# RWKV-7 triangle inversion in a hybrid encoder: the transposed inverses from VectorE's 32x32 block transposition

## The chip, the cores and the metric

The kernel runs on one core of a Trainium2 chip. The metric is the device time of one execution in microseconds (us), from the kernel's first to its last work. A timed run also holds what lies around the profiled span.

Engine names in the rows: PE is TensorE's matrix products and PEld its weight loads, DVE is VectorE, ACT is ScalarE, POOL is GpSimd, SP is SyncE, which issues the loads. PSUM is the memory that TensorE writes, in eight banks; the program calls it `banks`. `arena` is the part of SBUF that holds nearly all tensors.

## What is computed

One RWKV-7 layer and one attention layer, each followed by a routed mixture of experts, on 512 tokens of width 1024 in float32. The change is in the RWKV layer's recurrence, which runs forwards and backwards over the tokens for 16 heads of width 64:

```python
def wkv7_scan(r, w, k, v, a, b, reverse):
    def step(state, inp):
        r_t, w_t, k_t, v_t, a_t, b_t = inp
        sa = jnp.einsum('bhij,bhj->bhi', state, a_t)
        state = (state * w_t[:, :, None, :] + sa[..., None] * b_t[:, :, None, :]
                 + v_t[..., None] * k_t[:, :, None, :])
        y_t = jnp.einsum('bhij,bhj->bhi', state, r_t)
        return state, y_t
```

The kernel works in chunks of 64 tokens. Inside a chunk the recurrence is a linear system with a strictly triangular 64x64 matrix L, and the kernel needs the inverse of I - L for each chunk, head and direction.

## The kernel before

The heads are worked in eight pairs (`u` is 0 to 7). A pair has 2 heads, 2 directions (`d`) and 8 chunks of 64 tokens, so 32 triangular 64x64 matrices. A tensor of one direction holds 16 of them as 128 partitions (two chunks, one in each half) by 2 heads by 4 chunk pairs by 64 columns, 128x512 in all.

**The inversion.** It doubles the size of the inverted diagonal blocks five times, at levels 0 to 4. The inverse is block diagonal with blocks of 4, 8, 16, 32 and 64 after them. POOL cuts each level's part out of the masked matrix (`take_blocks`, line 1276) and makes the first U as identity plus block (line 1285). At each level a step X multiplies the blocks by the transposed inverse `Tm`. DVE adds the identity and copies X to SBUF (line 1369). A step U multiplies X and the inverse `Um` into the new inverse, and a step T multiplies the same two the other way round into the new transposed inverse, which the next level's X needs. ACT copies T (line 1215) and U (line 1217) to SBUF. At the last level there is no T. The first `Tm` comes from products of its own, the L products (line 934), which DVE masks (line 1343).

Each step is one call of `inverse_step` (line 865): 16 products of 64x64, each an instruction pair in the trace. `st` and `mv` come from one half of the partitions and the product lands in the same or the other half. `LEVEL_PLACE` and `slots` choose for each step which blocks change halves and so which corners of the array are used.

**The order.** Every engine's queue is written out by hand and runs in order; engines wait on semaphores. A name in `order` (line 497) gives each product a bank, and its turn in that bank. PE puts other work between the steps: the next pair's k projection behind level 0, the norm product `kn` and pieces of r behind X1 and U1, more of r and the turned y (`yT`) at level 2, the products `x0` ahead of T3 and U3, the low-rank pieces `("wa", 1)` behind U3, pieces of v at level 4. In the last pair, which prepares nothing, pieces of the output projection (`part`) stand there.

DVE does the next pair's preparation between its additions on X (`prep_dve`, line 602): `cum` 0 behind X0, `kn` behind X1, `kkn` (with the reciprocal, line 612) and `rate` 0 behind X2, `ops` 0 and the finish of y behind X3, `cum` 1 and `rate` 1 behind X4. ACT takes the exponentials of `cum` (lines 590 to 593), the square of k (line 573) and the copies of the projections between its copies of T and U.

## Time and profile before

| What | us |
| --- | --- |
| median of 3 runs | 1977.38 |
| lowest and highest run | 1976.2, 1982.22 |
| span of the profiled execution | 1975.9 |
| PE busy in it | 1822.9 |
| DVE busy | 811.1 |
| ACT busy | 532.0 |
| products of `inverse_step`, PE busy | 143.7 |

The eight pairs lie between 83 and about 660 us of the span. The rest is the start, the attention layer and the two mixtures of experts, whose weights come in while the load queues are nearly full. The rows of the trace give start, duration, engine, line, operation, tiles and count; an idle time ahead of the row stands in brackets with what ended it. "issue" means that nothing which the profile shows released the engine. Products are pipelined, so the time of a group is best read from the start of the row behind it.

### The profile page before, as it was taken

Reading aid. Unit: us, or ns where it says so; the run is one execution under the profiler, and the core shown is the slowest. Engines: PE = TensorE matmul, PEld = TensorE weight load, DVE = VectorE, ACT = ScalarE, POOL = GpSimd, SP = SyncE. Lnnn points to the kernel's source line nnn. Section 1 sums busy time; section 2 is a strip of 40 time slices with the busy share of each in tenths; the row PEclk is TensorE's granted clock in tenths of the full one; section 3 lists DMA queues with packets and bytes.
Section 4 is the critical chain, followed back from the end, with each engine's and each line's share of the span. In section 5 each row is a group of like instructions: output and inputs, shape, how many; then the busy total and the mean of one; then the engine's idle time right before and its main releaser. Section 6 shows DMA issues by size and latency. Waiting matters only on the chain. (4 is left out here: it accounts for less than half of the span.)

```text
span 1975.9 us, 44949 instructions
## 1 busy us (share of the span) xinstructions
PE 1822.9 (92%) x20008; PEld 945.8 (48%) x20008; DVE 811.1 (41%) x1501; ACT 532.0 (27%) x1025; POOL 239.3 (12%) x294
## 2 busy tenths in 40 slices
PE   7899999999989959999999889899995999998987
PEld 4466666666656433333333336566643333333332
DVE  7765656566563341122222213677714211222111
ACT  3344445345333211101111112566511111010110
POOL 2203203303303210000000001211120000000000
PEclk9999999999999979999999999899997999999999
DMA  4101011011021589999999990300075999999997
GB/s 125 36 28 35 25 34 36 22 44 34 15 100 63 198 351 387 428 426 427 427 428 428 427 365 2 118 24 30 6 320 221 392 427 427 427 427 428 426 427 320
DMA packets 85002, 459.99 MB, mean 233 GB/s; under 512 B 16709, under 2 KB 49866, under 8 KB 60234
## 3 DMA queue, kind: packets, MB, share of 16 engines
q1 hardware_dynamic: 82794, 449.78, 55.8%
q0 software_dynamic: 2016, 7.34, 0.9%
q8 instruction: 159, 2.61, 0.5%
q14 instruction: 33, 0.27, 0.0%
HBM read 449.23 MB, written 7.86 MB: 231 GB/s over the span
## 5 line engine op out<-in xcount | busy, mean ns | idle before, releaser
L1798 PE MATMUL banks<-arena 128*64 128x512 f32 x3072 | 683.4, 598 | 40.7 <-DMA arena<-in_moe_w_down 28.3
L1798 PEld LDWEIGHTS banks<-arena 128*64 128x64 f32 x3072 | 219.0, 137 | 466.7 <-issue 431.2
L1915 DVE TENSOR_TENSOR arena<-arena,banks 128x512 f32<-128x512 f32 x128 | 88.0, 688 | 313.1 <-PE banks L1852 313.1
L547 PE MATMUL banks<-arena 128*128 128x512 f32 x384 | 190.2, 616 | 0.1
L875 PEld LDWEIGHTS banks<-arena 64*64 64x64 f32 x7168 | 131.0, 136 | 74.0 <-issue 62.1
L875 PE MATMUL banks<-arena 64*64 64x64 f32 x7168 | 143.7, 223 | 16.6 <-issue 15.5
L1277 POOL TENSOR_TENSOR arena<-arena 128x512 f32<-128x512 f32 x80 | 101.3, 1293 | 422.3 <-DVE arena L1334 422.3
L1865 ACT ACTIVATE arena<-banks 128x512 f32<-128x512 f32 x32 | 34.1, 1067 | 395.5 <-PE banks L1798 395.5
L1902 DVE SCALAR_TENSOR_TENSOR arena<-arena,banks 128x512 f32<-128x512 f32 x32 | 34.0, 1063 | 219.5 <-ACT arena L1865 219.5
L1852 PE MATMUL banks<-arena 128*128 128x512 f32 x256 | 113.7, 597 | 3.0 <-ACTq L1874 3.0
L1905 DVE SCALAR_TENSOR_TENSOR arena<-arena,small,banks 128x512 f32<-128x512 f32 x32 | 35.5, 1109 | 174.0 <-PE banks L1798 174.0
L1882 POOL DMA_INDIRECT arena<-out_dram,small x14 | 13.6, 971 | 769.7 <-DVEq L1893 705.0
L1369 DVE TENSOR_TENSOR arena<-banks,arena 128x512 f32<-128x512 f32 x80 | 52.4, 688 | 124.6 <-PE banks L875 124.1
L547 PEld LDWEIGHTS banks<-arena 128*128 128x128 f32 x384 | 65.4, 189 | 59.3 <-issue 51.9
L1458 PE MATMUL banks<-arena 128*128 128x512 f32 x192 | 84.6, 594 | 1.3 <-POOLq L398 1.3
L1873 ACT COPY arena<-banks 64x512 f32<-64x512 f32 x64 | 37.1, 580 | 172.0 <-PE banks L1798 171.6
L1852 PEld LDWEIGHTS banks<-arena 128*128 128x128 f32 x256 | 47.3, 190 | 59.5 <-issue 58.2
L1868 ACT COPY arena<-banks 128x512 f32<-128x512 f32 x32 | 19.5, 609 | 194.3 <-PE banks L1824 194.3
L2317 PE MATMUL banks<-arena 96*128 96x512 f32 x128 | 61.4, 626 | 1.6 <-POOLq L398 1.6
L2182 PE MATMUL banks<-arena 128*128 128x192 f32 (+1 forms) x320 | 61.7, 347 | 1.1 <-DVE arena L2085 1.1
L2357 ACT ACTIVATE arena<-banks,small 128x512 f32<-128x512 f32 x64 | 49.8, 778 | 43.1 <-DVE small L2393 23.5
L2182 PEld LDWEIGHTS banks<-arena 128*128 128x128 f32 x320 | 55.9, 190 | 11.2 <-issue 7.0
(305 smaller groups left out, 2206.8 us busy)
## 6 DMA issues: line engine op xcount, KB each, us to landing
arena<-in_moe_w_gate SPq DMA_DIRECT2D x64, 2048.0 KB, 32.3
arena<-in_moe_w_up SPq DMA_DIRECT2D x64, 2048.0 KB, 34.9
arena<-in_moe_w_down SPq DMA_DIRECT2D x60, 2048.0 KB, 38.3
out_dram<-arena SPq DMA_DIRECT2D x12, 512.0 KB, 6.9
arena<-in_x SPq DMA_DIRECT2D x8, 512.0 KB, 7.4
arena<-in_rw_wr SPq DMA_DIRECT2D x8, 512.0 KB, 3.7
arena<-in_rw_wk SPq DMA_DIRECT2D x8, 512.0 KB, 3.7
arena<-in_rw_wv SPq DMA_DIRECT2D x8, 512.0 KB, 4.0
```

The lines of the kernel that those rows point to most:

```text
L547: last = nc.tensor.matmul(b[:, :], w_sl[:, n, k, :], xmix[n][:, k, :], start=(k == 0), stop=(k == ND - 1))
L875: last = nc.tensor.matmul(v[half[p ^ lands(h, m)], bank, token(n)], st(q, h, m), mv(q, h, m), start=True, stop=True)
L1277: nc.gpsimd.tensor_tensor(blocks[lv][d].rearrange("p h m j -> p (h m) j"), LRB[d].rearrange("p h m a j -> p (h m) a j")[:, :, 0, :], bc(le ...
L1369: nc.vector.tensor_tensor(Xm[d].rearrange("p (h m) j -> p h m j", h=2), two_banks(name).rearrange("p h (m j) -> p h m j", j=CH), bc(eye.un ...
L1458: last = nc.tensor.matmul(b[:, :], yT[n][:, k, tile(t)], wo_at[n][:, k, z * 512:(z + 1) * 512], start=(k == first and (n, t, z) != (1, 0, ...
L1798: last = nc.tensor.matmul(b[z * CAP:(z + 1) * CAP, :], st[:, k, :], ring[g % RING][:, k, z * 512:(z + 1) * 512], start=(c % 2 == 0 and k = ...
L1852: nc.tensor.matmul(b[:, :], combT[:, t * P:(t + 1) * P], ye[:, z * 512:(z + 1) * 512], start=True, stop=True).then_inc(full[COMB[j]], 1)
L1873: nc.scalar.copy(ye[e * CAP:(e + 1) * CAP, z * 512:(z + 1) * 512], b[z * CAP:(z + 1) * CAP, :])
L1915: nc.vector.tensor_tensor(xs, xs, b[:, :], ALU.add).then_inc(free[COMB[j]], 1)
L2182: last = nc.tensor.matmul(b[:, y * width:(y + 1) * width], cT[:, n0 + j, t * P:(t + 1) * P], w[:, j, :], start=(j == 0), stop=(j == n - 1))
L2317: nc.tensor.matmul(b[:, :], qkT[h][0][0:QK, t * P:(t + 1) * P], qkT[h][1][0:QK, :], start=True, stop=True).then_inc(full[aj[("S", u, h, t) ...
L2357: nc.scalar.activation(prob[h][:, t, :], b[:, :], ACT.Exp, bias=nmx[:, n:n + 1], scale=q_scale[u % 2][:, 2 * t + h:2 * t + h + 1], accum_o ...
```

## The change

T and L go. The transposed inverse is made by DVE's transposition, which turns each 32x32 block in its place. It suffices up to level 3, since the inverse that is needed transposed has no block over 32.

- `blocks_turned(d)`: DVE turns `blocks[0][d]`, SBUF to SBUF, in place of the L products and their masks, for direction 0 ahead of the MR masks and for direction 1 behind them.
- `inverse_turned(lv, d)`: at levels 0 to 3 DVE turns U's result out of PSUM into `Tm`, head 1 first, then head 0. ACT copies the same result into `Um`, head 0 first, then head 1. Two new semaphores per direction have each engine wait for the other at the half, so that the two never read the same bank.
- The blocks of head 0 stay in their half at every level. Those of head 1 are computed in the other half in every second step, so that a copy or a transposition moves them back by halves of the partitions.
- X of each level waits for `turned_ready`.
- On DVE both calls of `inverse_turned` stand behind the additions on X (and, where they are, behind the variance and scaling of y and `kn`), and ahead of `cum` 0 at level 0, of `kkn` and `rate` 0 at level 2 and of `ops` 0 and the finish of y at level 3.

```diff
-            order += [(("LR", 0, h, u), 2 + h) for h in range(2)] + [(("L", h, u), 6 + h) for h in range(2)]
+            order += [(("LR", 0, h, u), 2 + h) for h in range(2)]
...
-                if lv < LAST:
-                    order += [(("T", lv, d, u), (here, 2)[d]) for d in range(2)]
...
-        KEEP, HEADS, TILES = (lambda h, m: 0), (lambda h, m: h), (lambda h, m: m % 2)
-        LEVEL_PLACE = [KEEP, HEADS, TILES, HEADS, TILES, HEADS]
...
+        KEEP, HEADS = (lambda h: 0), (lambda h: h)
+        inverse_at = lambda lv: HEADS if lv else KEEP
...
-            for n in range(NT):
-                for bank in range(2):
-                    h, m = at[bank, n]
+            for m in range(NT):
+                for h in range(2):
                     for p in range(2):
-                        q = half[p ^ there(h, m)]
-                        last = nc.tensor.matmul(v[half[p ^ lands(h, m)], bank, token(n)], st(q, h, m), mv(q, h, m), start=True, stop=True)
+                        q = half[p ^ there(h)]
+                        last = nc.tensor.matmul(v[half[p ^ lands(h)], h, token(m)], st(q, h, m), mv(q, h, m), start=True, stop=True)
...
-                bs = [open_job(pe, rj, ("L", h, u)) for h in range(2)]
...
-                            job_read(pe, rj, ("T", lv - 1, d, u))
                             pe.wait_ge(blocks_ready, 12 * u + 4 + 2 * (lv - 1) + d + 1)
...
+                        pe.wait_ge(turned_ready[d], LEVELS * u + lv + 1)
+                        inverse_step(pe, ("X", lv, d, u), KEEP, inverse_at(lv), lambda q, h, m: blocks[lv][d][q, h, m, :],
+                                     lambda q, h, m: Tm[q, h, d, token(m)])
...
-                        if lv < LAST:
-                            inverse_step(pe, ("T", lv, d, u), LEVEL_PLACE[lv], KEEP, us, xs)
...
+                        inverse_step(pe, ("U", lv, d, u), inverse_at(lv), KEEP if lv else HEADS, lambda q, h, m: Xm[d][q, h * NT + m, :],
+                                     lambda q, h, m: Um[d][q, h, m, :])
```

ACT:

```diff
-                        if lv < LEVELS - 1:
-                            job_full(act, rj, ("T", lv, d, u))
-                            nc.scalar.copy(Tm[:, :, d, :], two_banks(("T", lv, d, u))).then_inc(free[rj[("T", lv, d, u)][0]], 1)
                         job_full(act, rj, ("U", lv, d, u))
...
+                        inverse, own = two_banks(("U", lv, d, u)), Um[d].rearrange("p h m j -> p h (m j)")
+                        last = nc.scalar.copy(own[:, 0, :], inverse[:, 0, :])
+                        if lv < LAST:
+
+                            last.then_inc(head_copied[d], 1)
+                            act.wait_ge(head_turned[d], LAST * u + lv + 1)
+                        if lv == 0:
+                            last = nc.scalar.copy(own[:, 1, :], inverse[:, 1, :])
+                        else:
+                            for q in range(2):
+                                last = nc.scalar.copy(own[half[1 - q], 1, :], inverse[half[q], 1, :])
+                        last.then_inc(free[rj[("U", lv, d, u)][0]], 1)
```

DVE:

```diff
+                def blocks_turned(d):
+                    dve.wait_ge(blocks_ready, 12 * u + 2 * d + 1)
+                    nc.vector.transpose(Tm[:, :, d, :], blocks[0][d].rearrange("p h m j -> p h (m j)")).then_inc(turned_ready[d], 1)
+
+                def inverse_turned(lv, d):
+
+                    job_full(dve, rj, ("U", lv, d, u))
+                    inverse = two_banks(("U", lv, d, u))
+                    if lv:
+                        last = nc.vector.transpose(Tm[:, 1, d, :], inverse[:, 1, :])
+                    else:
+                        for q in range(2):
+                            last = nc.vector.transpose(Tm[half[1 - q], 1, d, :], inverse[half[q], 1, :])
+                    last.then_inc(head_turned[d], 1)
+                    dve.wait_ge(head_copied[d], LAST * u + lv + 1)
+                    nc.vector.transpose(Tm[:, 0, d, :], inverse[:, 0, :]).then_inc(turned_ready[d], 1)
...
-                    if lv == 0 and more:
-                        prep_dve(dve, ("cum", 0), rj, u, (u + 1) % 2)
                     if lv == 1 and u:
                         y_scale(dve, u)
                     if lv == 1 and more:
                         prep_dve(dve, ("kn",), rj, u, (u + 1) % 2)
+                    if lv < LAST:
+                        for d in range(2):
+                            inverse_turned(lv, d)
+                    if lv == 0 and more:
+                        prep_dve(dve, ("cum", 0), rj, u, (u + 1) % 2)
                     if lv == 2 and more:
                         prep_dve(dve, ("kkn",), rj, u, (u + 1) % 2)
                         prep_dve(dve, ("rate", 0), rj, u, (u + 1) % 2)
```

## Rows read from the trace of the kernel before

**Rows 1.** The page's first part: busy time, share, instructions.
```profile
PE 1822.9 (92%) x20008; PEld 945.8 (48%) x20008; DVE 811.1 (41%) x1501; ACT 532.0 (27%) x1025; POOL 239.3 (12%) x294
```

**Rows 2.** Grouped instructions: count, busy us, mean ns, idle before, releasers.
```profile
L875 PE MATMUL banks<-arena 64*64 64x64 f32 x7168 | 143.7, 223 | 16.6 <-issue 15.5 <-ACT arena L1215 1.1
...
L1343 DVE TENSOR_TENSOR arena<-banks,arena 128x512 f32<-128x512 f32 x16 | 10.2, 682 | 0.4 <-PE banks L934 0.4
...
L1399 DVE TENSOR_TENSOR arena<-banks,arena 128x256 f32<-128x256 f32 x32 | 13.4, 417 | 10.7 <-PE banks L1085 10.7
```

**Rows 3.** PE in order of time, pair u=2: start, duration, count, idle before.
```profile
227.43 1.11 PE L934 MATMUL banks<-arena 64*64 64x64 f32 x64
228.36 1.06 PE L833 MATMUL banks<-arena 64*64 64x128 f32 x32
...
238.04 2.08 PE L875 MATMUL banks<-arena 64*64 64x64 f32 x64
...
241.97 3.02 PE L875 MATMUL banks<-arena 64*64 64x64 f32 x128
244.92 5.42 PE L547 MATMUL banks<-arena 128*128 128x512 f32 x12
...
251.36 1.12 PE L559 MATMUL banks<-arena 128*128 128x512 f32 x2
...
254.13 2.10 PE L875 MATMUL banks<-arena 64*64 64x64 f32 x128
256.15 1.98 PE L547 MATMUL banks<-arena 128*128 128x512 f32 x4
...
263.10 0.66 PE L824 MATMUL banks<-ident,arena 128*128 128x128 f32 x4
...
267.50 1.04 PE L875 MATMUL banks<-arena 64*64 64x64 f32 x54
270.70 1.76 PE L875 MATMUL banks<-arena 64*64 64x64 f32 x74 [2.17 <-issue]
...
276.69 1.16 PE L875 MATMUL banks<-arena 64*64 64x64 f32 x64
```

**Rows 4.** DVE in order of time, pair u=2.
```profile
241.37 0.42 DVE L618 TENSOR_SCALAR arena<-arena 128x512 f32<-128x512 f32 x1
...
243.16 0.69 DVE L626 TENSOR_TENSOR arena<-arena 128x512 f32<-128x512 f32 x1
...
260.03 3.34 DVE L612 RECIPROCAL arena<-arena 128x512 f32<-128x512 f32 x1
...
266.66 1.29 DVE L1369 TENSOR_TENSOR arena<-banks,arena 128x512 f32<-128x512 f32 x2
267.86 0.68 DVE L640 TENSOR_TENSOR arena<-arena 128x512 f32<-128x512 f32 x1
...
271.65 0.69 DVE L1316 TENSOR_TENSOR arena<-arena 128x512 f32<-128x512 f32 x1
```

**Rows 5.** ACT in order of time, pair u=2.
```profile
226.97 0.38 ACT L1264 COPY arena<-banks 128x256 f32<-128x256 f32 x1
227.38 0.74 ACT L1262 COPY arena<-banks 64x256 f32<-64x256 f32 x2
...
245.55 0.63 ACT L590 ACTIVATE arena<-arena 128x512 f32<-128x512 f32 x1
...
246.77 0.63 ACT L593 ACTIVATE arena<-arena 128x512 f32<-128x512 f32 x1
...
250.37 0.69 ACT L573 ACTIVATE arena<-banks,small 128x512 f32<-128x512 f32 x1 [2.97 <-PE banks L547]
```

**Rows 6.** PE in order of time, pair u=6: behind U2, and U4.
```profile
549.61 0.66 PE L824 MATMUL banks<-ident,arena 128*128 128x128 f32 x4
...
567.76 1.16 PE L875 MATMUL banks<-arena 64*64 64x64 f32 x64
```

**Rows 7.** Busy time by stretch: PE, PEld, DVE, ACT, POOL, granted clock, DMA share, GB/s.
```profile
559.00:561.00 2.00, 1.86 (x60) 1.78 (x60) 0.00 (x0) 0.59 (x1) 0.00 (x0) 0.50 1.03 422
```

More of the change, by code:

```diff
@@ L155, in trunk @@
         strict_incl = [body(2, CH) for _ in range(2)]
-        lower4 = body(2, CH)
         level_mask = body(LEVELS, CH)
@@ L296, in trunk @@
         blocks_ready = sem("blocks_ready")
+        turned_ready = [sem(f"inverse_turned{d}") for d in range(2)]
+        head_copied = [sem(f"first_head_copied{d}") for d in range(2)]
+        head_turned = [sem(f"second_head_turned{d}") for d in range(2)]
         chain_ready = [sem(f"chain_ready{d}") for d in range(2)]
@@ L473, in levels_dve @@
             nc.vector.tensor_scalar(level_mask[:, 0, :], xor64, 4.0, None, ALU.is_lt)
-            dve.drain()
-            for d in range(2):
-                nc.vector.tensor_tensor(lower4[:, d, :], strict_incl[1 - d][:, 0, :], level_mask[:, 0, :], ALU.mult)
             for n in range(1, LEVELS):
@@ L842, in two_banks @@
             return all_banks[:, b * 512:(b + 2) * 512].rearrange("p (h n) -> p h n", h=2)[:, :, 0:NT * CH]
-        KEEP, HEADS, TILES = (lambda h, m: 0), (lambda h, m: h), (lambda h, m: m % 2)
-        LEVEL_PLACE = [KEEP, HEADS, TILES, HEADS, TILES, HEADS]
-        def slots(there, lands):
-            move = lambda h, m: there(h, m) ^ lands(h, m)
-            by_bank = [[(h, m) for h in range(2) for m in range(NT) if move(h, m) == bank] for bank in range(2)]
-            if not by_bank[1]:
-                by_bank = [[(h, m) for m in range(NT)] for h in range(2)]
-            return {hm: (bank, n) for bank in range(2) for n, hm in enumerate(by_bank[bank])}
-        def step_slots(kind, lv):
-            if lv < 0:
-                return slots(KEEP, KEEP)
-            if kind == "X":
-                return slots(KEEP, LEVEL_PLACE[lv])
-            return slots(LEVEL_PLACE[lv], KEEP if kind == "T" else LEVEL_PLACE[lv + 1])
-        FINAL = step_slots("U", LEVELS - 1)
+        KEEP, HEADS = (lambda h: 0), (lambda h: h)
+        inverse_at = lambda lv: HEADS if lv else KEEP
         def inverse_step(pe, name, there, lands, st, mv):
@@ L927, in pairs_pe @@
                 across(pe, "LR", Bt[0], 0, u)
-                bs = [open_job(pe, rj, ("L", h, u)) for h in range(2)]
-                for d in range(2):
-                    for m in range(NT):
-                        for p in range(2):
-                            c = 2 * m + p
-                            o = (d * NT + m) * CH
-                            last = [nc.tensor.matmul(bs[h][half[p], o:o + CH], AR[u % 2][d][half[h], 0, c, :], Bt[d][half[h], token(c)],
-                                                     start=True, stop=True) for h in range(2)]
-                for h in range(2):
-                    last[h].then_inc(full[rj[("L", h, u)][0]], 1)
                 across(pe, "LR", Bt[1], 1, u)
@@ L961, in pairs_pe @@
                         if lv == 0:
-                            for h in range(2):
-                                job_read(pe, rj, ("L", h, u))
-                                if d:
+                            if d:
+                                for h in range(2):
                                     job_read(pe, rj, ("MR", 0, h, u))
@@ L1050, in pairs_pe @@
                         for p in range(2):
-                            last = [nc.tensor.matmul(bs[h][half[p], m * P:(m + 1) * P], Um[d][half[p ^ h], FINAL[h, m][0], FINAL[h, m][1], :],
+                            last = [nc.tensor.matmul(bs[h][half[p], m * P:(m + 1) * P], Um[d][half[p ^ h], h, m, :],
                                                      AQ[d][half[p ^ h], h, m, :, :].rearrange("p a b -> p (a b)"), start=True, stop=True)
@@ L1339, in pairs_dve @@
                 masked("LR", 0, LRB[0])
-                for h in range(2):
-                    name = ("L", h, u)
-                    b = job_full(dve, rj, name)
-                    nc.vector.tensor_tensor(Tm[:, h].rearrange("p d (m j) -> p d m j", j=CH), b[:, :].rearrange("p (d m j) -> p d m j", d=2, j=CH),
-                                            bc(lower4.unsqueeze(2), P, 2, NT, CH), ALU.mult).then_inc(free[rj[name][0]], 1)
                 masked("LR", 1, LRB[1])
@@ L1353, in pairs_dve @@
                 masked("MR", 1, MRK[1])
+                blocks_turned(1)
                 def part_added(t, z):
```

14 lines of the change are left out of this document (2 added, 12 removed).

## The prediction

> **What bounds the kernel now.** I read the page's busy line first: TensorE (PE) is busy for 92% of the span, VectorE (DVE) for 41% [rows 1]. The change lies in the eight head pairs, which fill the span from 83 to about 660 us, so the next view is the grouped instructions: the 64x64 products of line 875 are 7168 instructions, two for each of 448 steps of 16 products, and PE was idle ahead of them for only 16.6 us in all, of which 15.5 are "issue" (nothing in the profile released it) [rows 2]. So PE's own work sets the time there. The third view is PE in order of time in one pair, u=2, from 226.5 to 299 us [rows 3], the fourth DVE and ScalarE (ACT) in the same pair [rows 4, 5]. In them the reader is to see that other engines end their work just in time: DVE's chain of reciprocal, product and rates starts at 260.03 and runs straight into the additions on X3 at 266.66, whose result PE takes at 267.50.
>
> **What is removed on PE.** I call a step one inverse_step of one direction. The four steps T1, U1 (both directions) take from 254.13 to the next row at 256.15, 2.0 us, so 0.5 us a step. The same four at level 0 take 241.97 to 244.92, 2.95 us [rows 3]: X0 and T0 send every product from a half of the array to the same half, so that two corners of it are in use instead of four, and T0 costs 0.98 a step (X0, unchanged, does too: 2.0 us for its pair at 238.04). The L products take from 227.43 to 228.36, 0.93 us. The new placement of the blocks (heads 0 stay, heads 1 change sides) still uses four corners in X from level 1 on and in every U, so what remains keeps its price. Removed per pair: L 0.93, T0 1.95, T1, T2 and T3 1.0 each, together 5.9 us; 47 us over eight pairs. If all of it were kept, that would be 2.4% of the time.
>
> **What is added on DVE and ACT, and its price.** Per pair DVE loses two masked L reads of 682 ns [rows 2] and gains two transposes of 128x512 (an estimated 0.6 each, as the masks follow one another) and, at each of levels 0 to 3 and for each direction, one or two of half a result and one of the other half. No trace here shows a DVE transpose. The nearest row is a 128x256 addition out of PSUM, 417 ns [rows 2]; the floor is the cost of nothing (a copy that overlaps wholly with ACT's), the ceiling twice the row, were the 4-byte block turned in two passes. I take the row, 0.42. ACT loses the T copies and splits each U copy into one 128x256 (0.38 us) and, from level 1 on, two of 64x256 (0.74 for both) [rows 5]. The two engines wait for one another at the half: ACT copies head 0 while DVE turns head 1, then they change over. For the second direction the same again, behind the first. Walked with those rows from the moment U of direction 0 is full: ACT 0.38, a handover of about 0.1, 0.7, then 0.38 for direction 1, a handover, and DVE's last 0.42. Both directions are turned about 1.65 us after U's last product is issued. ACT, not DVE, paces it, so a transpose at twice the price adds only 0.9 us to it.
>
> The Trainium skill (VectorE: DVE Perf Modes, The three transpose paths) prices a DVE transpose of 128x128 in bf16 at 311 ns. With 128 more columns at the slope between this trace's 417 and 682 ns rows, my estimate from that page would be 0.44 us, and the sum would move by 1 us; no run here shows it yet.
>
> **Where the new waits fall.** X of the next level now needs U's result turned, where before it needed T's. PE has other work between: after U0 5.3 us of key projections (the row at 244.92), after U1 1.9 us (the row at 256.15) [rows 3], after U2 2.3 us (the 4.4 from 263.10 to 267.50 less X3 and the x0 products, 2.1), after U3 the low-rank pieces, an estimated 1.1 us. All but a few tenths of the 1.65 is covered everywhere. So the turning itself costs PE next to nothing. What costs is DVE's order. Its two turnings stand in its queue ahead of the next pair's preparation, and wait for U:
>
> - Level 0. The cumulation (241.37 to 243.85, 2.5 us, [rows 4]) ran while PE did T0; now it starts 2.2 us after U0's end. ACT's three exponentials (1.85 us) and then the square (0.69) [rows 5] follow it: 2.2 + 2.5 + 1.85 + 0.7 puts the square at 7.2 after the end of U0, where PE, after 5.34 of projections and 1.1 of X1, asks for it at 6.4. With handovers less than 0.8, I take a wait of 0.45 us at the norm product that stood at 251.36.
> - Level 2, the main term. The reciprocal started at 260.03, which is 3.07 us before U2's end at 263.10 [rows 3, 4]. Now it starts 1.65 us after it. Its chain up to the additions on X3 takes 6.63 us (260.03 to 266.66), the first addition with its handover 0.8. So U3 can start 9.1 us after U2's end. PE is there after 4.4 us (267.50 minus 263.10). Wait: 4.7 us, in each of pairs 0 to 6.
> - Level 3. From U3's start: 1.0 us of steps, 1.65 of turning, then the operands (267.86 to 270.89, 3.03) and the finish of y (to 272.25, 1.4) stand ahead of the additions on X4, 0.8 more. 9.1 + 1.0 + 1.65 + 3.03 + 1.4 + 0.8 = 17.0 us after U2's end for the start of U4. In that long idle time I expect the clock to fall and U3 to run at half speed, which adds 0.5: 17.5. In pair 0, without the finish of y but with the v projection waiting for ACT behind the operands, 17.1.
>
> Before, the same stretch, from the row after U2 to the start of U4, took 13.59 in pair 2 (263.10 to 276.69, [rows 3]) and 18.15 in pair 6 (549.61 to 567.76, [rows 6]); pairs 0, 1, 3, 4, 5 read 10.9, 11.8, 11.4, 11.7 and 11.8. The seven sum to 89.2 us. They hold most of the "issue" gaps, 2.17 us in pair 2 at 270.70 [rows 3], in the middle of a step while a weight load of 512 KB is landing, which I read as waiting for code. With PE waiting for DVE there, such a gap is hidden. That is why I compare with 89.2 and don't add the waits to it.
>
> **The sum**, against the profiled execution (span 1975.9; the median of the runs is 1977.4, 1.5 above): L, 8 x 0.93 = 7.4 saved. X0 to U2, pairs 0 to 6: T0, T1, T2 3.95 less the 0.45 wait, 3.5 x 7 = 24.5 saved. U2 to U4 in these pairs: 6 x 17.5 + 17.1 = 122.1 against 89.2, 32.9 lost. The last pair prepares nothing: 4.95 saved, about 0.8 lost at levels 3 and 4 where only 1 us of output projection covers the turning, 4.2 saved. In the sum 3.2 saved, and about 1 more from a sixth fewer PE instructions to load elsewhere: 4 us. Forecast: 1973.4 us. So nearly the whole 47 us goes into waits for DVE.
>
> L's place in the queue has cover of its own: DVE turns block 0 behind the bonus product, when GpSimd (POOL) has made it (POOL starts when the first masked reads are done); behind it stand the MR masks, whose products come later. Block 1 is turned after the last mask, 0.9 us before X0 of direction 1 asks for it. I cost both at nothing; without that cover up to 0.6 a pair. After the pairs nothing changes, and the expert weights' loads, which start at the end of the pairs, move with it.
>
> **Rivals.** (1) The cover holds: DVE's preparation is not on the path, because I misplace it. PE's savings stay: 47 us less the level-0 wait, 1932 us. For it: DVE's 41%. Against: the 6.63 us chain has 0.1 us of slack already now [rows 3, 4]. (2) The transposes are slow, twice my price or more: 0.9 us in each of the two turnings on the path, 14 stretches, 13 us: 1986. It decides from 0.6 us a transpose. (3) The clock. In pair 6, where the stretch from U2 to U4 took 18.15 us and PE idled in it, the granted clock was 0.50, 1.2 GHz, from 559 to 561 [rows 7]. Every pair will now idle 4.7 us ahead of U3. If the low level reaches U4 and the PQ products as well (1.1 + 1.0 + 1.8 us at full speed), they cost 2 us more in each of seven pairs: 1987, the slower side. It decides where PE idles about 1 us or more again between X4 and U4. The Trainium skill (TensorE: Matmul & The Clock Gate, What's actually happening) says that the low clock is the default and activity releases it; pair 6 agrees with its 0.50, and by that rule this rival is what happens if the activity of U3 to X4 is not enough. (4) The code gaps are not hidden but move to other places: up to 10 us, inside the upper range.
>
> **How the numbers follow.** Chances: forecast 0.55, (1) 0.15, (2) 0.13, (3) 0.17. The forecast's own range is 1965 to 1982: down by 8 if the clock stays high (0.5 x 6) and the turning's copies overlap better (0.4 x 14), up by 9 if one code gap in three is not hidden (5 of the 15.5 us) and ACT's handovers cost 0.3 more (0.3 x 14). A difference of 0.3%, 5.9 us, is about what a measurement of this kernel can tell. So 1971.5 and 1983.3 part the cases. Of the forecast 0.23 lies below 1971.5, 0.24 within, 0.08 above; (1) is faster; (2) gives 0.04 same and 0.09 slower, (3) 0.04 and 0.13. Together faster 0.38, same 0.32, slower 0.30. The range leaves out (1) and a little above: 1958 to 1990.
>
> **What would show it.** In the changed kernel's profile: no T steps and no L, 3.95 us less from X0 to U2; the transposes' own row near 420 ns; DVE's reciprocal starting behind the transposes, about 1.6 us after U2; PE idle before U3 for 4 to 5 us with DVE's addition as releaser, in seven of eight pairs; a second wait before U4; the granted clock lower around U3. Wrong if the reciprocal is over before X3, if the idle time before U3 is under 2 us, or if the waits stand at X1 to X4 instead.

## The result, and the profile after

| | before | after |
| --- | --- | --- |
| median of the runs, us | 1978.27 (4 runs) | 2002.63 (4 runs) |
| span of the profiled execution, us | 1975.9 | 2001.1 |
| mean granted clock | 0.976 | 0.962 |

The changed kernel takes 1.0128 times as long, with a 95% interval of 1.0112 to 1.0143. It is slower by 24 us, and lies 12.6 us above the upper end of the range. The page's busy line of the changed kernel, to be read against [rows 1]:

```profile
PE 1799.9 (90%) x17448; PEld 908.6 (45%) x17448; DVE 895.2 (45%) x1643; ACT 537.3 (27%) x1105; POOL 244.0 (12%) x294
```

PE's busy time falls by 23 us and DVE's rises by 84. The 23 are less than the 47 priced for the products taken away, because other products now run at a lower clock, as shown below; in e10, the last of the changed kernel's variants, PE is busy for 1777.2 us, 45.7 less than before. The grouped instructions of the changed kernel, against [rows 2]:

```profile
L544 PE MATMUL banks<-arena 128*128 128x512 f32 x384 | 199.1, 640 | 11.5 <-ACT arena L584 11.5
L852 PE MATMUL banks<-arena 64*64 64x64 f32 x5120 | 110.6, 233 | 36.9 <-DVE arena L1351 33.2 <-DVE arena L1313 3.6
L556 PE MATMUL banks<-arena 128*128 128x512 f32 x16 | 12.1, 847 | 19.7 <-ACT arena L570 19.7
...
L1326 DVE STREAM_TRANSPOSE arena<-banks 128x256 f32<-128x256 f32 x64 | 28.8, 450 | 11.3 <-ACT arena L1175 10.8
L1320 DVE STREAM_TRANSPOSE arena<-banks 128x256 f32<-128x256 f32 x48 | 20.8, 434 | 39.9 <-PE banks L852 39.7
L1323 DVE STREAM_TRANSPOSE arena<-banks 64x256 f32<-64x256 f32 x32 | 14.3, 447 | 11.3 <-PE banks L852 10.9
L1313 DVE STREAM_TRANSPOSE arena<-arena 128x512 f32<-128x512 f32 x16 | 11.2, 698 | 0.0
```

The steps (now line 852) are 5120 instructions where there were 7168, and the "issue" gaps of 15.5 us (time in which nothing that the profile shows held the engine; the prediction calls them code gaps) are gone from this group. Three waits stand there instead: 33.2 us for DVE's additions on X (line 1351), 19.7 us for ACT's square of k (line 570) ahead of the norm product, and 11.5 us at the v projection (line 544). The transposes cost 434 to 450 ns for half a result and 698 ns for a block of 128x512.

PE in order of time in pair 2 of the changed kernel, the same stretch as [rows 3]:

```profile
244.24 1.15 PE L852 MATMUL banks<-arena 64*64 64x64 f32 x32
245.77 1.15 PE L852 MATMUL banks<-arena 64*64 64x64 f32 x32 [0.38 <-DVE arena L1313]
...
248.76 1.16 PE L852 MATMUL banks<-arena 64*64 64x64 f32 x64
249.85 5.42 PE L544 MATMUL banks<-arena 128*128 128x512 f32 x12
255.20 1.16 PE L852 MATMUL banks<-arena 64*64 64x64 f32 x64
259.49 2.05 PE L556 MATMUL banks<-arena 128*128 128x512 f32 x2 [3.13 <-ACT arena L570]
261.33 3.62 PE L544 MATMUL banks<-arena 128*128 128x512 f32 x4
264.88 1.39 PE L852 MATMUL banks<-arena 64*64 64x64 f32 x64
...
271.12 1.16 PE L852 MATMUL banks<-arena 64*64 64x64 f32 x64
...
281.60 1.98 PE L852 MATMUL banks<-arena 64*64 64x64 f32 x64 [4.73 <-DVE arena L1351]
...
288.59 1.10 PE L544 MATMUL banks<-arena 128*128 128x512 f32 x2 [1.76 <-ACT arena L584]
290.02 1.20 PE L852 MATMUL banks<-arena 64*64 64x64 f32 x64 [0.33 <-DVE arena L1351]
```

X0 is at 244.24, U0 at 248.76, X1 at 255.20, U1 at 264.88, U2 at 271.12, U3 at 281.60, U4 at 290.02. The wait of 4.73 us ahead of U3 was expected. The one of 3.13 us ahead of the norm product, between X1 and U1, was expected at 0.45. Behind it the same products take twice as long: the four of r 3.62 us.

With the step starts of all pairs read in this way, the difference of the two spans divides as follows (negative is saved).

| stretch | predicted, us | measured, us |
| --- | --- | --- |
| start of the pair to X0, eight pairs (no L) | -7.4 | -15.0 |
| X0 to the end of U2, pairs 0 to 6 | -24.5 | +8.6 |
| end of U2 to U4, pairs 0 to 6 | +32.9 | +32.8 |
| X0 to U4, last pair | -4.2 | -3.5 |
| U4 to the next pair | 0 | +2.1 |
| sum | -3.2 | +25.0 (spans: +25.2) |

One stretch holds the miss: X0 to the end of U2, by 33.1 us. The others differ by 7.6 us or less, the largest of them to the good.

DVE and POOL of the changed kernel behind level 0 in pair 2, in order of time:

```profile
252.25 0.82 DVE L615 TENSOR_SCALAR arena<-arena 128x512 f32<-128x512 f32 x1
253.15 2.13 DVE L619 TENSOR_TENSOR_SCAN arena<-arena 128x512 f32<-128x512 f32 x1
255.35 1.54 DVE L623 TENSOR_TENSOR arena<-arena 128x512 f32<-128x512 f32 x1
256.81 1.28 DVE L1351 TENSOR_TENSOR arena<-banks,arena 128x512 f32<-128x512 f32 x2
```

```profile
250.29 8.96 POOL L1244 TENSOR_TENSOR arena<-arena 128x512 f32<-128x512 f32 x6
```

In the kernel before, the scan (its neighbours are in [rows 4]) and POOL's six operations were:

```profile
241.86 1.23 DVE L622 TENSOR_TENSOR_SCAN arena<-arena 128x512 f32<-128x512 f32 x1
```

```profile
244.51 7.41 POOL L1277 TENSOR_TENSOR arena<-arena 128x512 f32<-128x512 f32 x6
```

The cumulation (lines 615, 619, 623) starts 2.4 us after U0's end, close to the 2.2 of the prediction, but takes 4.6 us instead of 2.5. What differs is POOL, which cuts the blocks of the later levels (line 1244) from 250.29 to 259.25. In the kernel before POOL did that from 244.51, just after the cumulation had ended at 243.85; beside the cumulation it had only tensors of 128x8. POOL's own six operations also take longer, 8.96 us against 7.41.

### The profile page after: what moved, and what is told of

It reads as the page before. It is cut to its first block and busy times, and to the rows that moved or that the text cites. A ratio compares the mean times of both kernels' runs of the same rounds, so it can differ in the third digit from the quotient of the medians.

```text
span 2001.1 us, 40027 instructions
## 1 busy us (share of the span) xinstructions
PE 1799.9 (90%) x17448; PEld 908.6 (45%) x17448; DVE 895.2 (45%) x1643; ACT 537.3 (27%) x1105; POOL 244.0 (12%) x294
## 5 line engine op out<-in xcount | busy, mean ns | idle before, releaser
L544 PE MATMUL banks<-arena 128*128 128x512 f32 x384 | 199.1, 640 | 11.5 <-ACT arena L584 11.5
L1244 POOL TENSOR_TENSOR arena<-arena 128x512 f32<-128x512 f32 x80 | 112.5, 1433 | 457.9 <-DVE arena L1301 457.9
L852 PEld LDWEIGHTS banks<-arena 64*64 64x64 f32 x5120 | 98.6, 145 | 102.2 <-issue 60.9
L852 PE MATMUL banks<-arena 64*64 64x64 f32 x5120 | 110.6, 233 | 36.9 <-DVE arena L1351 33.2
L1837 PE MATMUL banks<-arena 128*128 128x512 f32 x256 | 113.6, 597 | 3.0 <-ACTq L1859 3.0
L1443 PE MATMUL banks<-arena 128*128 128x512 f32 x192 | 84.6, 594 | 1.3 <-POOLq L400 1.3
L1175 ACT COPY arena<-banks 128x256 f32<-128x256 f32 x80 | 29.9, 373 | 122.1 <-PE banks L852 121.0
```

Source lines behind the costliest of these rows:

```text
L544: last = nc.tensor.matmul(b[:, :], w_sl[:, n, k, :], xmix[n][:, k, :], start=(k == 0), stop=(k == ND - 1))
L852: last = nc.tensor.matmul(v[half[p ^ lands(h)], h, token(m)], st(q, h, m), mv(q, h, m), start=True, stop=True)
L1244: nc.gpsimd.tensor_tensor(blocks[lv][d].rearrange("p h m j -> p (h m) j"), LRB[d].rearrange("p h m a j -> p (h m) a j")[:, :, 0, :], bc(le ...
L1443: last = nc.tensor.matmul(b[:, :], yT[n][:, k, tile(t)], wo_at[n][:, k, z * 512:(z + 1) * 512], start=(k == first and (n, t, z) != (1, 0, ...
L1837: nc.tensor.matmul(b[:, :], combT[:, t * P:(t + 1) * P], ye[:, z * 512:(z + 1) * 512], start=True, stop=True).then_inc(full[COMB[j]], 1)
```

## The experiments

My theory after the result: the 33.1 us are the cumulation, slowed beside POOL, which makes the square of k late; the wait for it also lets the clock fall. The rivals: waiting for U itself is the cost, wherever the cumulation stands; and the clock around U3, not the waits, is what is lost. All runs against the kernel before, on the same chip each:

| run | median us | before us | ratio (95%) | span us |
| --- | --- | --- | --- | --- |
| e1_cum_ahead | 1975.28 | 1979.68 | 0.9977 (0.9966 to 0.9988) | 1973.2 |
| e2_before_waits | 2010.95 | 1979.68 | 1.0158 (1.0141 to 1.0174) | 2009.8 |
| e3_pool_later | 1979.19 | 1979.68 | 1.0002 (0.9991 to 1.0014) | 1977.2 |
| e4_root_early | 1995.93 | 1979.68 | 1.0095 (1.0075 to 1.0116) | 1990.6 |
| e5_cum_root | 1980.99 | 1979.9 | 1.0015 (1.0 to 1.0029) | 1978.8 |
| e6_y_in_chain | 1980.34 | 1979.9 | 1.0008 (0.9994 to 1.0023) | 1979.5 |
| e7_ops_behind | 1972.72 | 1979.9 | 0.9968 (0.9954 to 0.9982) | 1973.4 |
| e8_kept_busy | 1980.96 | 1979.9 | 1.0007 (0.9993 to 1.0021) | 1980.3 |
| e9_no_reciprocal | 1956.56 | 1978.74 | 0.989 (0.9873 to 0.9906) | 1959.4 |
| e10_ops_behind | 1943.13 | 1978.74 | 0.9822 (0.9806 to 0.9839) | 1942.0 |
| e11_before_no_recip | 1975.24 | 1978.74 | 0.9986 (0.9977 to 0.9996) | 1973.6 |
| e12_before_same_order | 1980.21 | 1979.67 | 1.001 (0.9997 to 1.0023) | 1978.8 |

**e1_cum_ahead** is the changed kernel with the cumulation ahead of the transposes of level 0.

```diff
+                    if lv == 0 and more:
+                        prep_dve(dve, ("cum", 0), rj, u, (u + 1) % 2)
...
                         for d in range(2):
                             inverse_turned(lv, d)
-                    if lv == 0 and more:
-                        prep_dve(dve, ("cum", 0), rj, u, (u + 1) % 2)
```

> The changed kernel with one move: the cumulation of level 0 stands ahead of the transposes of U0 again. Theory (order and sharing): in the changed kernel the cumulation came late and ran beside GpSimd's block cutting, so that PE waited 3.1 us at the norm product in pairs 1 to 6 and then ran at half clock. Ahead of the transposes it takes 2.5 us again, the wait at the norm product is under 0.5 us, U1 starts 14.6 to 15.2 us after X0 instead of 18.0 to 20.6, and the time falls by 25 to 32 us to 1970 to 1977. The 4.4 us wait ahead of U3 stays. Rival (the transposes themselves, their copies or handovers are the cost): less than 5 us better, over 1997.

The span falls by 27.9 us. DVE and PE in order of time, pair 2 of e1:

```profile
245.00 0.42 DVE L615 TENSOR_SCALAR arena<-arena 128x512 f32<-128x512 f32 x1
245.49 1.23 DVE L619 TENSOR_TENSOR_SCAN arena<-arena 128x512 f32<-128x512 f32 x1
246.79 0.69 DVE L623 TENSOR_TENSOR arena<-arena 128x512 f32<-128x512 f32 x1
```

```profile
253.14 1.13 PE L556 MATMUL banks<-arena 128*128 128x512 f32 x2
...
272.52 1.99 PE L852 MATMUL banks<-arena 64*64 64x64 f32 x64 [4.73 <-DVE arena L1351]
...
279.53 1.10 PE L544 MATMUL banks<-arena 128*128 128x512 f32 x2 [1.09 <-ACT arena L584]
```

The norm product has no wait and runs in 1.13 us instead of 2.05. U1 starts 14.8 us after X0 where the changed kernel needs 20.6. In the grouped rows the wait at line 556 falls from 19.7 to 1.3 us, and PE's busy time falls by 3.2 us at line 556 and by 7.3 at line 544, while it rises by 1.4 at line 852: 27.5 of the 27.9. So two thirds of what level 0 cost are the wait, one third the slower clock behind it. The wait ahead of U3 stays at 4.73.

**e3_pool_later** leaves the order of DVE and holds POOL instead: it cuts the later blocks only when the cumulation is done.

```diff
                     if lv == 1 and u:
                         y_rstd(pool, u)
+                    if lv == 1 and u < NPAIR - 1:
+                        pool.wait_ge(cum_ready, 2 * u + 1)
```

> The changed kernel, in which GpSimd cuts the blocks of levels 2 to 4 only when the cumulation of level 0 is done. Theory (the cumulation takes 4.5 us instead of 2.5 because GpSimd works beside it): its three operations take 0.42, 1.23 and 0.69 us as in the kernel before, the wait at the norm product falls from 3.1 to about 1.1 us, and with fewer clock drops the time falls by 12 to 28 us to 1975 to 1991. Rival (they are slow for another reason, as the transposes ahead of them or ScalarE beside them): the cumulation stays at 4.5 us and the time at 2000 to 2005.

The scan and the norm product in the grouped instructions of e3:

```profile
L619 DVE TENSOR_TENSOR_SCAN arena<-arena 128x512 f32<-128x512 f32 x8 | 9.8, 1225 | 0.6
...
L556 PE MATMUL banks<-arena 128*128 128x512 f32 x16 | 8.8, 630 | 6.7 <-ACT arena L570 6.7
```

The mean of the scan is 1903 ns in the changed kernel and 1225 here, with the same instructions in the same order on DVE. The wait at line 556 is 0.95 us in every pair that prepares a next one, and no low clock follows it. The span falls by 23.9 us to 1977.2. This is the world that the prediction assumed, and its median of 1979.19 is 5.8 us above the forecast, 2.3 of which lie in the kernel before, which took 1979.68 there and 1977.38 in the rows of the prediction. The stretch from X0 to the end of U2 is 25.1 us shorter in the seven pairs. It shows POOL's blocks beside the cumulation as the cause of these 25.1 of the 33.1 us.

**e2_before_waits** is the kernel before, T and L kept and nothing transposed, with DVE made to wait for U where the change waits, and the cumulation behind that wait.

```diff
-                    if lv == 0 and more:
-                        prep_dve(dve, ("cum", 0), rj, u, (u + 1) % 2)
...
                         prep_dve(dve, ("kn",), rj, u, (u + 1) % 2)
+                    if lv < LAST:
+                        for d in range(2):
+                            job_full(dve, rj, ("U", lv, d, u))
+                    if lv == 0 and more:
+                        prep_dve(dve, ("cum", 0), rj, u, (u + 1) % 2)
```

> The kernel before, with T and L and no transpose, in which VectorE only waits for both U results at levels 0 to 3, at the places where the changed kernel turns them, and cumulates behind the wait at level 0. Theory (VectorE's order is the cost): PE waits 0.5 to 3 us at the norm product and 3.2 us ahead of T3, with the clock lower behind both, so the time rises by 18 to 35 us to 1996 to 2013 although nothing is computed more. Rival (the cost lies in transposes, split copies and handovers): within 5 us of the kernel before, 1973 to 1983.

Two groups of e2, and PE in its pair 2:

```profile
L622 DVE TENSOR_TENSOR_SCAN arena<-arena 128x512 f32<-128x512 f32 x8 | 15.2, 1904 | 0.6
...
L875 PE MATMUL banks<-arena 64*64 64x64 f32 x7168 | 150.6, 231 | 28.7 <-DVE arena L1369 24.0 <-issue 4.3 <-ACT arena L1215 0.4
```

```profile
267.00 1.10 PE L559 MATMUL banks<-arena 128*128 128x512 f32 x2 [1.29 <-ACT arena L573]
286.37 2.10 PE L875 MATMUL banks<-arena 64*64 64x64 f32 x128 [3.14 <-DVE arena L1369]
```

With no transpose in the program the scan has the same 1904 ns, the "issue" gaps shrink from 15.5 to 4.3 us in this group, and the kernel loses 31 us. What slows the change is DVE's waiting for U and what it pushes back, not the transposition.

**e8_kept_busy** is e1 with four products of 128x512 more where PE waits ahead of U3; their results are overwritten.

```diff
+                    if lv == 3 and more:
+                        b = open_job(pe, rj, ("U", 3, 0, u))
+                        for _ in range(4):
+                            nc.tensor.matmul(b[:, :], head_ones, in_chunk, start=True, stop=True)
```

> The kernel with the first move alone (cumulation ahead of the transposes of U0), with four products of 128x128 by 512 columns whose result is overwritten put into PE's 4.4 to 4.7 us wait ahead of U3, 3.4 us of work. If the low clock behind that wait costs something of its own: U3 to X4 takes 2.1 us instead of 3.9 and the time falls by 3 to 10 us, to 1965 to 1972. If VectorE's chain hides it: U3 to X4 is short but the time stays within 3 us of 1975.

PE in order of time, pair 2 of e8:

```profile
271.11 3.70 PE L967 MATMUL banks<-arena 128*128 128x512 f32 x8
275.90 1.29 PE L852 MATMUL banks<-arena 64*64 64x64 f32 x64 [1.10 <-DVE arena L1355]
...
282.46 2.05 PE L544 MATMUL banks<-arena 128*128 128x512 f32 x2 [2.90 <-ACT arena L584]
```

From U3 to X4 it takes 2.3 us instead of 3.9, so the clock did rise; but the v projection then waits 2.90 us for ACT instead of 1.09, and U4 starts no sooner (1.4 us sooner over all seven pairs together). The slow U3 costs next to nothing here, because DVE and ACT set U4.

The time is 5.7 us above e1's, more than either theory allowed. What is lost lies behind U4: from there to the next pair the seven stretches take 167.1 us against 160.8 in e1. In five of them (pairs 0, 1, 2, 5 and 6) the clock is at its low level when U4 starts, in e1 in two. Four us from U4 in pairs 3 and 5 of e8 (busy PE, PEld, DVE, ACT, POOL, then granted clock, DMA share and GB/s):

```profile
357.00:361.00 4.00, 4.00 (x148) 3.13 (x141) 3.77 (x7) 3.15 (x8) 0.00 (x0) 1.00 0.16 58
501.50:505.50 4.00, 3.97 (x70) 2.38 (x70) 3.78 (x7) 2.21 (x6) 0.00 (x0) 0.50 0.19 70
```

From U4 to the next pair it is 22.4 us in pair 3 and 25.2 in pair 5. So a low clock that reaches U4 does cost. Why it came there more often in e8 stays open.

**e4_root_early** shortens the chain ahead of U3: ACT takes the root before its copies of U1, DVE the reciprocal behind level 1. **e5_cum_root** adds e1's edit.

```diff
+                    if lv == 1 and more:
+                        prep_act(act, ("kkn",), rj, u)
+                        nc.scalar.activation(table, mhalf[:, 0:1], ACT.Tanh)
                     for d in range(2):
                         job_full(act, rj, ("U", lv, d, u))
...
-                    if lv == 2 and more:
+                    if lv == 1 and more:
                         prep_dve(dve, ("kkn",), rj, u, (u + 1) % 2)
+                    if lv == 2 and more:
```

> The changed kernel with the root taken by ScalarE ahead of the copies of U1, and the reciprocal and its product on VectorE ahead of the additions on X2 instead of behind the transposes of U2. Theory (the 4.4 us wait ahead of U3 is the reciprocal's chain of 6.6 us behind the transposes): the wait ahead of U3 falls to 0.3 to 1.5 us, a new one of up to 2 us appears ahead of U2, U2 to U4 takes 13.5 to 15 us instead of 17.5 to 19, and the time falls by 12 to 25 us to 1978 to 1991. Rival (the wait is for code or loads and only shows there): less than 5 us better.

> Both moves at once on the changed kernel: the cumulation ahead of the transposes of U0, and root and reciprocal ahead of the additions on X2. Theory (two waits for VectorE, each with its own place): U1 starts 14.8 us after X0 as with the first move alone, the wait ahead of U3 is 1.5 us or less instead of 4.4 to 4.7, a wait of about 1.6 us stands ahead of U2, and the gains add: 5 to 15 us below the kernel with the first move alone, 1960 to 1970. Rival (the wait ahead of U3 only moves on to the operands' chain ahead of U4 and the v projection): within 4 us of the first move alone, 1971 to 1979.

Both missed: e4 is 6.7 us below the changed kernel, not 12 to 25, and e5 is 5.7 above e1; both lie outside what either theory allowed. PE's waits in pair 2 of e5:

```profile
257.95 1.53 PE L852 MATMUL banks<-arena 64*64 64x64 f32 x64 [1.25 <-ACT arena L1187]
...
263.51 1.73 PE L852 MATMUL banks<-arena 64*64 64x64 f32 x64 [2.11 <-DVE arena L1351]
...
273.32 0.34 PE L852 MATMUL banks<-arena 64*64 64x64 f32 x6 [1.62 <-issue]
...
278.26 1.10 PE L544 MATMUL banks<-arena 128*128 128x512 f32 x2 [2.45 <-ACT arena L584]
```

The wait at U3 is gone, and 1.25 us at X2 (ACT's copies now stand behind the root), 2.11 at U2 (the additions behind the reciprocal), 1.62 of "issue" and 1.36 more at the v projection have come. The group of line 852 has 37.4 us of idle time, as in e1 (37.6). The reciprocal of 3.31 us fits at neither of the two places tried.

**e6_y_in_chain** is e5 with the finish of y taken out of level 3 into the chain behind the levels. **e7_ops_behind** moves more there from around U4.

```diff
-                    if lv == 3 and u:
+                    if lv == 3 and u and not more:
...
+                    if n == 3 and u and more:
+                        y_finish(dve, *rj[("yT", u)], (u - 1) % 2, y_out[u % 2])
```

```diff
-                    if lv == 4 and more:
-                        proj_piece(pe, rj, "v", u, 0)
...
-                if more:
-                    proj_piece(pe, rj, "v", u, 1)
...
-                    proj_piece(pe, rj, "v", u, 2)
+                    for k in range(3):
+                        proj_piece(pe, rj, "v", u, k)
...
-                    if lv == 3 and more:
+                    if lv == 4 and more:
                         prep_act(act, ("wa", 1), rj, u)
...
+                    if lv == 3 and more:
+                        prep_dve(dve, ("ops", 0, (0,)), rj, u, (u + 1) % 2)
                     if lv < LAST:
                         for d in range(2):
                             inverse_turned(lv, d)
...
-                    if lv == 3 and more:
-                        prep_dve(dve, ("ops", 0, (0, 1, 2)), rj, u, (u + 1) % 2)
+                    if lv == 4 and more:
+                        prep_dve(dve, ("ops", 0, (1, 2)), rj, u, (u + 1) % 2)
```

In e7 `rate` 1 also moves, behind DVE's copies of PQ of direction 1.

> As the kernel with both moves, and y of the pair before is finished (two operations of VectorE, 1.4 us) in the idle stretch of the state chain instead of ahead of the additions on X4. Theory (what stands ahead of X4's additions on VectorE delays U4 one for one): 0.7 to 1.4 us less in each of pairs 1 to 6, 4 to 8 us. Rival (U4 waits for ScalarE's tanh behind the operands, through the v projection's bank, and not for y): under 2 us.

> As the kernel before it, and the rest of the operands of level 3 stands behind the additions on X4 (its first two operations ahead of the transposes of U3), the v projection's first two pieces behind PQ, the rates of direction 1 behind the copies of PQ. Theory: with no preparation between U2 and U4 that is not covered, U2 to U4 takes 8.5 to 11 us and the time is 20 to 40 us below the kernel before, 1940 to 1960. Rival (VectorE's whole work of a pair is now the bound wherever it is put, so the wait moves behind PQ): 1960 to 1970, with PE waiting ahead of the ZM products.

Moving y alone does nothing that can be measured. With the wait at the v projection gone as well (14.4 us in e6, 0.0 in e7), e7 gains 7.6 us on e6, and its waits at X2 (1.24) and U2 (2.11) and the gap (1.89) stand as in e5. I had expected 20 to 40 us, and 1972.72 lies outside both theories. Between U2 and U4 the seven pairs take 20.9 us less than in e6, but from U4 to the next pair 15.1 more: most of what was moved is paid there. The waits at X2 and U2 are the reciprocal's, so I took it away altogether.

**e9_no_reciprocal** is e1 with the inverse root computed another way, as exp(-ln(x)/2) on ACT.

```diff
-                nc.scalar.activation(rk_cols, rk_cols, ACT.Sqrt).then_inc(knorm_root, 1)
+                nc.scalar.activation(rk_cols, rk_cols, ACT.Ln)
+                act.drain()
+                nc.scalar.activation(rk_cols, rk_cols, ACT.Exp, scale=-0.5).then_inc(knorm_root, 1)
...
-                nc.vector.reciprocal(rk_cols, rk_cols)
-                dve.drain()
...
+                    if lv == 2 and more:
+                        prep_dve(dve, ("kkn",), rj, u, (u + 1) % 2)
                     if lv < LAST:
                         for d in range(2):
                             inverse_turned(lv, d)
                     if lv == 2 and more:
-                        prep_dve(dve, ("kkn",), rj, u, (u + 1) % 2)
```

> The changed kernel with the cumulation ahead of the transposes of U0, and without VectorE's 3.3 us reciprocal: ScalarE makes the inverse root as exp(-ln/2) where it took the root, and VectorE only multiplies, ahead of the transposes of U2. Theory (the wait ahead of U3 is the length of VectorE's chain behind the transposes of U2, 6.6 us): the chain is 2.4 us, the wait ahead of U3 is under 0.6 us instead of 4.4 to 4.7, U2 to U4 takes 14 us instead of 19, and the time falls by 15 to 30 us against the first move alone, to 1945 to 1960. Rival (code loads, which those waits hide, come back, or the operands' chain ahead of U4 takes it): 1965 to 1973.

Pair 2 of e9, PE in order of time, then a group of e9:

```profile
264.98 1.27 PE L852 MATMUL banks<-arena 64*64 64x64 f32 x58 [0.18 <-DVE arena L1351]
...
272.30 2.04 PE L544 MATMUL banks<-arena 128*128 128x512 f32 x2 [2.45 <-ACT arena L586]
```

```profile
L852 PE MATMUL banks<-arena 64*64 64x64 f32 x5120 | 112.1, 229 | 15.4 <-issue 7.0 <-DVE arena L1313 3.6 <-DVE arena L1351 2.5
```

The wait for DVE's additions, 33.8 us in e1, is 2.5 us. The "issue" gaps reappear with 7.0 us, and the v projection waits longer. The gain on e1 is 18.7 us by the medians and 17 by the two ratios, since the two ran on different chips.

**e10_ops_behind** is e9 with e6's and e7's moves; **e11_before_no_recip** is the kernel before with e9's inverse root, and **e12_before_same_order** the kernel before with all of e10's edits that it can take. They ask whether the gain is the transposition's at all.

> As e9_no_reciprocal, with the finish of y in the state chain, most of the operands behind the additions on X4, the v projection's first two pieces behind PQ and the rates of direction 1 behind the copies of PQ. Theory (every wait for VectorE between U2 and PQ has its place in the order): U2 to U4 takes 9 to 10.5 us and the time is 1930 to 1948. Rival (the pair is then bound by VectorE as a whole or by code loads of 1 to 3 us a pair): 1950 to 1965.

> The kernel before with the same exp(-ln/2) in place of root and reciprocal. Theory (its reciprocal chain ends just as X3 comes, so that PE does not wait for it): within 4 us of the kernel before, 1974 to 1983. Rival (the reciprocal costs something there too, so that what e9 gains is not the change's): 5 to 15 us faster.

> The kernel before, with T and L, and with every other edit of e10_ops_behind that can be made in it: no reciprocal, the finish of y in the state chain, the operands behind X4, the v pieces behind PQ, the rates behind the PQ copies. Theory (TensorE's own work bounds the kernel before, so a better order of VectorE gives it nothing, and the gain of e10 needs T and L gone): 1968 to 1980. Rival (e10's gain is the order's and not the transposes'): 1945 to 1960.

The steps in the grouped instructions of e10, then of e12:

```profile
L852 PE MATMUL banks<-arena 64*64 64x64 f32 x5120 | 109.7, 224 | 18.2 <-issue 6.1 <-DVE arena L1310 3.6 <-DVE arena L1348 3.1
```

```profile
L875 PE MATMUL banks<-arena 64*64 64x64 f32 x7168 | 145.2, 224 | 20.9 <-issue 17.3 <-DVE arena L1366 2.3 <-ACT arena L1212 1.2
```

e10 is faster than the kernel before by 1.8%, 35.6 us. From U2 to U4 e10 takes 10.6 to 13.2 us, not the 9 to 10.5 expected, though its time is in the expected range. The same order without the transposition gives nothing, and e10 against e12 is 37 us. So of the 47 us that the change was priced to take off PE, some 37 can be had, once DVE's chain is short enough and nothing else stands around U4.

## Why the prediction was wrong

The sign of its sum was wrong, and one term did it.

- **Level 0, the step that failed.** It put the square of k at 7.2 us after U0's end and the wait at 0.45 us. The path was the right one (the cumulation moved behind the turning, ACT's exponentials behind it, PE at the norm product), but the cumulation was priced at its old 2.5 us, from rows beside which POOL worked on nothing larger than 128x8, and took 4.6. Measured wait: 3.13 us, 19.7 in all. I had followed what stands behind the moved step on DVE, ACT and PE, and not what runs on POOL at its new time. The rows of POOL showed it: its six block operations fill the 7.4 us right behind the old place. e3 shows the term by itself, 25.1 of the 33.1 us. The other 8 are small: its own sum gave 7.2 less 6.4, 0.8 us, of which it took 0.45 without a reason, and e3 measured 0.95; X0 of direction 1 waits for its transposed block, 0.37 us in pairs 1 to 6 and 1.32 in pair 7 (3.6 in all), where I had written nothing, so the "0.9 us before X0 asks for it" was too kind; and T0 to T2 took 3.7 us off pair 2 of e1, not 3.95.
- **The clock behind that wait,** which the prediction looked for only at U3 and later. In pair 2 the norm product and the four of r take 2.05 and 3.62 us. Window by window (busy PE, PEld, DVE, ACT, POOL, then granted clock, DMA share and GB/s) in the changed kernel:

```profile
259.50:264.50 5.00, 5.00 (x6) 1.81 (x6) 1.48 (x3) 0.32 (x1) 0.00 (x0) 0.50 0.01 3
417.00:422.00 5.00, 4.96 (x73) 2.73 (x74) 2.71 (x6) 1.68 (x5) 0.00 (x0) 1.00 0.01 2
281.60:286.00 4.40, 4.40 (x88) 2.78 (x92) 3.39 (x8) 2.21 (x6) 0.00 (x0) 0.51 0.01 4
```

  0.50 is the 1.2 GHz level. Pairs 1, 2, 3, 5 and 6 fall to it behind the norm product's wait; pair 4, the second window, does not, and its U1 starts 18.0 us after X0 where the other five need 19.7 to 20.6. So the clock costs up to 2.6 us a pair. The wait before both is the same, as PE's rows for pairs 3 and 4 show:

```profile
337.94 2.05 PE L556 MATMUL banks<-arena 128*128 128x512 f32 x2 [3.12 <-ACT arena L570]
...
417.04 1.10 PE L556 MATMUL banks<-arena 128*128 128x512 f32 x2 [3.12 <-ACT arena L570]
```

- **Level 2, the main term, held.** 4.7 us predicted; 4.73 measured in pair 2 and 4.3 to 4.4 in the six others, with DVE's addition as releaser. It did not depend on level 0: e1 and e3 have the same wait.
- **Level 3 held.** U2 to U4 was given 122.1 us for seven pairs and took 122.0. The fall of the clock at U3 was in it (third window above, 0.51), as 0.5 us of length. The clock did fall, but e8, where it does not fall at U3, takes 122.1 us for the same seven stretches: the 0.5 met the length by luck. Its chain was described less well than its length: the release at U4 is split between the v projection, which waits 1.76 us for ACT's line 584, and the 0.33 that U4 itself waits for DVE behind it.
- **L** saved 15.0 us and not 7.4. Pairs 1 and 6 saved the 0.93 that its products cost; pair 2 itself saved 1.24 and pair 7 4.7. In the kernel before, that stretch also held "issue" gaps of 0.9 to 2.0 us in pairs 0, 4, 5 and 7 and some slower products, which one pair could not show. This was luck for the sum. From U4 to the next pair 2.1 us more were lost: 0.7 in pair 4, where the granted clock is 0.50 when U4 starts, 1.05 in pairs 3 and 6, in part because PE idles longer there, the rest spread over the others.
- **The count of steps.** 7168 instructions are 224 steps of 32, not 448 of 16. The 0.5 us a step was read from the rows and does not depend on it.
- **The transposes** were priced at 417 ns and took 434 to 450. The Trainium skill (VectorE: DVE Perf Modes, The three transpose paths) led to an estimate of 0.44, and the trace agrees. Half the partitions save nothing: 64x256 takes 447 ns.
- **The rivals.** (1), the cover holds: refuted, the wait at U3 is there. (2), slow transposes: refuted by the 434 to 450 ns. (3), the clock: the mechanism is real, the place was mostly another. It was to decide where PE idles 1 us or more between X4 and U4. In the changed kernel PE idles 1.3 to 2.0 us there in all seven pairs, and the low level is at U4 in one of them, pair 4; in e8 it is there in five, and the stretch behind U4 is 6.3 us longer than in e1. So idling there does not decide it. What the changed kernel lost to the clock it lost behind the norm product, where the prediction had no term. (4), code gaps that move: hardly in the changed kernel, where they are hidden, but in e5, e7 and e9, wherever PE waits less.

Taken together, 1973.4 with the 33.1 us of the one stretch added and the 7.6 of L taken off is 1998.9; with the 2.1 behind U4 and 0.7 of the last pair it is 2001.7, against 2002.6.

## What to carry to other kernels

When a step is moved on a queue, look at what every other engine does at its new time, and not only at who waits for it: a price read from a row holds for what ran beside it there. An engine at 41% that works just in time has no room for one more wait in its order; what is taken from the bound engine comes back only when the chain behind the new wait is made shorter, and one has to clear each next wait in turn (e9, then e10). The experiment that parts the price of new instructions from that of their waits is the old kernel with the waits alone (e2).

## What the runs showed of the hardware

- **DVE beside POOL.** While POOL multiplies tensors of 128x512 in SBUF, some of DVE's operations from SBUF take longer: a scalar operation 0.82 us against 0.42, the scan 2.13 against 1.23, a subtraction 1.54 against 0.69, and the scaling of y 1.79 against 0.68. POOL's own take 1.49 each against 1.24. Not every operation from SBUF is hit: a reduction of 128x512 beside POOL keeps its 0.68, and the transposes of 128x512 from SBUF to SBUF, half of them wholly beside POOL, took 0.70 each. The two additions that read PSUM (256.81, 1.28 us for both) and the transposes out of PSUM stay at their price beside the same POOL work. The Trainium skill (GPSIMD Engine Reference, 1. Specifications) says that the SBUF interfaces are shared with VectorE, with contention for instructions in a 2-port mode or with two SBUF inputs. The scan, the subtraction and the scaling have two SBUF inputs, so the trace agrees. No run here shows in which mode the scalar operation ran.
- **The clock.** A wait of 3.12 us was followed by 1.2 GHz in pair 3 and by 2.4 GHz in pair 4. The same wait does not always have the same price. The Trainium skill (TensorE: Matmul & The Clock Gate, What's actually happening) has the low clock as the default that activity releases; the 0.50 behind the wait agrees with it, and what kept pair 4 at 1.00 stays open.
- **Code gaps.** The 15.5 us of "issue" in the middle of steps shrink when PE waits for other engines: 4.3 us in e2, none in the group of line 852 in the changed kernel, 7.0 again in e9. A gap of this kind counts only where the engine isn't waiting anyway. That it is code loading is borne out by the trace, though no run tests it by changing the code's length: in the pairs of the kernel before, all 15 "issue" gaps of PE over 0.4 us end 1.24 to 1.53 us after a 16 KB packet of the DMA queue named "instruction" has come in (at 269.17 for the gap that ends at 270.70). Only 8% of that time lies 1.2 to 1.6 us behind such a packet. In e2, 7 of 7 such gaps end there too, in e9 5 of 5, in e10 11 of 12.
- **The inverse root.** A logarithm and an exponential on ACT in place of the square root took 26.5 us of reciprocals (eight of 3.31 us) off DVE. In the kernel before, where the reciprocal's chain ends just in time, that is worth 3.5 us (e11); where DVE's chain is the wait it is worth 17 to 19 (e9 against e1, with the product moved ahead of the transposes).
